# A hybrid decoder block on 8 cores: another order of the attention's units, squares on ScalarE, the reciprocals' product over 128 rows

## The chip, the cores and the metric

One Trainium2 chip, 8 cores, each running the same program on its own half of one batch row: 4096 tokens of its own and 2048 tokens before them (the halo), of which it needs keys and values only. The metric is the device time of the slowest core, in microseconds; smaller is better. The kernel before ran at 1793.55, 1798.75 and 1802.84 us.

The engines of a core are TensorE (PE: matmuls; its weight loads are listed apart, as PEld), VectorE (DVE), ScalarE (ACT), GpSimd (POOL) and SyncE (SP), which only starts transfers here. GpSimd starts transfers too, those that convert float32 to bfloat16 on the way among them.

## The reference

```python
hn = rms_norm(h, norm1_g);  proj = hn @ w_in             # q, k, v: 12 heads of 64; u, z: 4 groups of 64
for window, dilation in ((128, 1), (512, 4), (2048, 16)):
    # per residue class modulo `dilation`: a causal band of 129 keys, blocks of 128 queries
    scores = q @ k.T - slope * distance;  p = exp(scores - m);  l = sum(p)
    o = (p @ v) / l;  lse = m + log(l)
attn = sum over the three of softmax(lse) * o            # = (sum of p @ v) / (sum of l)
gmlp = gelu(u) * (tril(w_s) @ layer_norm(gelu(z)) + b_s) # chunks of 128 tokens
mixed = concat(rms_norm(attn), rms_norm(gmlp));  h = h + mixed @ w_out
h = h + square(relu(rms_norm(h) @ w_ff1)) @ w_ff2;       out = rms_norm(h)
```

The three dilations share one denominator, so a core adds three unnormalised products into one float32 accumulator and divides once, by multiplying with a reciprocal.

## The kernel before, in words

The order of all instructions is written out by hand, engine by engine; semaphores tie the engines together, and every engine works through its own list in order. Four phases follow each other.

**Projections.** 48 tiles of x (128 tokens) are loaded, normalised, transposed on TensorE and multiplied with the weights for the halo's keys, all values and the gMLP. Loop `J` goes over groups of four tiles. Values go to DRAM (`vs`), with a column block of ones beside them, so that a product with them gives the sum of the softmax as well.

**Attention.** A pass `P` (0 to 11) is one pair of heads for one half of the tokens (2048). It has 24 slots `k`, one unit each. A unit is 256 queries of both heads under one dilation: scores (`qk`, L1091, two per pair of slots and two slots ahead), `exp` (ScalarE, L1278), the product with the ALiBi table (`bias`, VectorE, L1521), the product with the values (`pv`, L1110), and the result taken out of PSUM into `acc`. Before, the unit of slot k is `(k // 8, k % 8)`: eight units of dilation 1, eight of 4, eight of 16. A unit of dilation 1 is copied into `acc`, by ScalarE for units 0, 2, 4, 6 (`ACT_UNITS`, L1285) and by VectorE for the others (L1552); those of dilation 4 and 16 are added by VectorE (L1554). The product of slot k writes PSUM bank 4 + k % 2, so it waits until slot k - 2 has been taken out (`unit_left`).

In the same slots TensorE fills in other work (`slot_parts`): in passes 0 to 10 the query and key projections of the next pass (`pj`, L1022, 8 matmuls of 512 columns over three slots, taken out by ScalarE, L1256 and L1259), and for each pass four products `rb` (L1030): the reciprocals of the sums, split into three bfloat16 terms, stand in the rows of `rt`, and a 0/1 matrix `bsel` spreads them over the 128 partitions. VectorE multiplies `acc` with the result into `att` (L1497). The sums themselves go to `dn` by DMA (`fetch_sums`, L805), VectorE takes reciprocals (L1558), GpSimd splits them (L813 to L823). The `rb` of pass Q stand at slots 19 and 22 of pass Q + 1 and 1 and 4 of pass Q + 2 (`RB_AT`), ahead of the `pj` part of the slot.

Pass 11 has no projection to fill in. There TensorE fills in the first tile of the next phase: sums of squares (`sm`, L1038), the output projection (`oa`, `og`, L1047, added to h by VectorE, L1485), the norm (ScalarE L1299 to L1303, VectorE L1505), transposes (`th`, L1053, taken out at L1489) and, in the last eight slots, the first tiles of the MLP.

**MLP.** Eight token tiles T of 512: `ff1` (L1067, 32 tiles f), relu (ScalarE, L1321), square (GpSimd, L845), `ff2` (L1143). The prologue of tile T + 1 is filled in between the `ff1` of T. The squares that `sm` sums are made by GpSimd (`square_attn`, L838): 8 instructions for T = 0 in pass 10, 8 for T = 1 at the end of pass 11.

**Transfers.** SP loads the values of the next pass into three tiles, one for each dilation, as soon as the pass before has used them up (`load_values`, L592 and L594, waiting on `pv_mm`): dilation 1 after slot 8, 4 after slot 16, 16 after the last. It also stores `att`, and loads `w_out` in 8 pieces in passes 7 to 9 (`load_wof`), which ScalarE scales into `wo` (`fold_gain`, L1292, three in pass 8, three in 9, two in 10). GpSimd converts the MLP weights from DRAM to DRAM (`cast_w1` L827, `cast_w2` L831): 1 MB read and 0.5 MB written each, two in every pass 0 to 10, four in pass 11, six in the MLP.

## Time and profile before

| | |
|---|---|
| three runs | 1793.55, 1798.75, 1802.84 us |
| profiled execution | 1793.56 us; span of its slowest core 1792.5 us, of the others 1775.9 to 1788.1 us |
| busy: PE, DVE, ACT, POOL | 1707.6, 798.8, 795.6, 516.9 us |
| PE matmuls of ff2 (L1143) and ff1 (L1067) | 443.3 and 442.2 us |
| PE: pj (L1022), pv (L1110), qk (L1091), rb (L1030) | 214.4, 179.1, 97.8, 19.0 us |
| ACT exp (L1278) | 280.1 us, 288 instructions |
| DVE bias (L1521), adds (L1554) | 208.9, 124.6 us |
| POOL squares of the attention (L838) | 66.0 us, 64 instructions |

The busy time of the page adds up what each engine did; that of matmuls is modelled, since they overlap each other. Where an engine is said to be idle, the page names what ended the idle time. The page is that of core 5, the slowest; the other cores run the same program.

### The profile page before, as it was taken

What the parts mean: (1) busy time and instruction counts of PE and PEld (TensorE: products, weight loads), DVE (VectorE), ACT (ScalarE), POOL (GpSimd) and SP (SyncE); (2) the same over time, 40 slices, a digit from 0 to 9 for tenths busy, and PEclk for the clock granted to TensorE, in tenths of its full rate; (3) what the DMA queues carried; (4) which work ended last, traced back from release to release, by engine and by line L of the source; (5) the groups of instructions that cost most, each with busy time, mean ns of one, the idle gap of its engine ahead of it and who ended that gap; (6) DMA issues with size and microseconds to landing.
All of it is one profiled execution on the core that took longest, in us unless ns stands there. A gap on an engine that the chain in (4) does not pass through costs nothing.

```text
span 1792.5 us, 33603 instructions; the slowest of 8 cores (1775.9 to 1792.5 us)
## 1 busy us (share of the span) xinstructions
PE 1707.6 (95%) x11508; PEld 892.7 (50%) x11508; DVE 798.8 (45%) x1114; ACT 795.6 (44%) x1409; POOL 516.9 (29%) x582
## 2 busy tenths in 40 slices
PE   3999999999999998789999999999999999999997
PEld 1555554665656565444444444444444444444443
DVE  3766662787888888844032042141241230230102
ACT  3766755887888886533033032132132231230311
POOL 2122222131122223165234133142152342240430
PEclk9999999999999999999999999999999999999999
DMA  9766647798888996777742653563455446426433
GB/s 229 198 169 178 163 124 190 179 208 180 210 198 210 240 233 173 208 202 181 253 165 88 242 193 112 189 247 115 172 207 188 157 150 226 162 106 223 151 112 113
DMA packets 157747, 324.53 MB, mean 181 GB/s; under 512 B 74752, under 2 KB 92416, under 8 KB 155664
## 3 DMA queue, kind: packets, MB, share of 16 engines
q1 hardware_dynamic: 144176, 283.54, 49.7%
q0 software_dynamic: 13408, 38.84, 12.2%
q8 instruction: 99, 1.62, 0.4%
q14 instruction: 64, 0.52, 0.1%
HBM read 297.25 MB, written 62.39 MB: 201 GB/s over the span
## 4 chain that ended last, share of the span: by engine, by line
PE 88%; DMA 5%; issue 3%; ACT 2%; DVE 1%; POOL 1%; SPq 0%; ACTq 0%; DVEq 0%; POOLq 0%
PE ps L1143 25%; PE ps L1067 24%; PE ps L1022 8%; PE ps L980 7%; PE ps L1110 6%; PE ps L1047 6%; PE ps L1091 4%; PE ps L955 3%; PE ps L971 2%; DMA xt<-x_own 2%; DMA vaug<-vs 1%; PE ps L936 1%; ACT P L1278 1%; DMA g2bc<-g_bc 1%; PE ps L1030 1%
## 5 line engine op out<-in xcount | busy, mean ns | idle before, releaser
L1143 PE MATMUL ps<-W2b,aT 128*128 128x512 bf16 x2048 | 443.3, 379 | 0.0
L1067 PE MATMUL ps<-hn2T,W1b 128*128 128x512 bf16 x1984 | 442.2, 380 | 0.0
L845 POOL TENSOR_TENSOR aT<-rl 128x512 bf16<-128x512 f32 x256 | 274.0, 1079 | 449.0 <-ACT rl L1321 448.1
L1143 PEld LDWEIGHTS ps<-W2b,aT 128*128 128x128 bf16 x2048 | 200.4, 98 | 241.6
L1278 ACT ACTIVATE P<-ps 128x1024 bf16<-128x1024 f32 x288 | 280.1, 1029 | 90.9 <-PE ps L1091 89.8
L1067 PEld LDWEIGHTS ps<-hn2T,W1b 128*128 128x128 bf16 x1984 | 193.2, 98 | 230.1 <-issue 2.1
L1321 ACT ACTIVATE rl<-ps 128x512 f32<-128x512 f32 x256 | 152.4, 598 | 305.8 <-PE ps L1067 267.9
L1563 DVE TENSOR_TENSOR h<-h,ps 128x512 f32<-128x512 f32 x64 | 44.0, 688 | 487.1 <-PE ps L1143 487.1
L1521 DVE TENSOR_TENSOR P<-P,wt 128x1024 bf16<-128x1024 bf16 x288 | 208.9, 728 | 67.1 <-ACT P L1278 63.4
L1327 ACT ACTIVATE junkc<-h 128x512 bf16<-128x512 f32 x64 | 40.4, 632 | 403.0 <-DVE h L1563 396.2
L1022 PE MATMUL ps<-hnT,wqk 128*128 128x512 bf16 x768 | 214.4, 386 | 1.8 <-issue 1.2
L1110 PEld LDWEIGHTS ps<-P,vaug 128*128 128x128 bf16 x1920 | 145.6, 99 | 99.3 <-issue 45.9
L1110 PE MATMUL ps<-P,vaug 128*128 128x128 bf16 (+1 forms) x1920 | 179.1, 233 | 13.5 <-DVE acc L1554 8.3
L1554 DVE TENSOR_TENSOR acc<-acc,ps 128x512 f32<-128x512 f32 x192 | 124.6, 681 | 6.8 <-PE ps L1110 6.7
L1047 PE MATMUL ps<-wo,mixT 128*128 128x512 bf16 x512 | 123.4, 384 | 4.2 <-DVE h L1485 2.6
L838 POOL TENSOR_TENSOR sq<-mixT 128x512 bf16<-128x512 bf16 x64 | 66.0, 1067 | 170.3 <-DMA mixT<-mixs 166.5
L1485 DVE SCALAR_TENSOR_TENSOR h<-ps,ra,h 128x512 f32<-128x512 f32 x64 | 48.0, 750 | 126.2 <-PE ps L1047 126.1
L1091 PE MATMUL ps<-qT,kT 64*128 64x128 bf16 (+1 forms) x1920 | 97.8, 237 | 6.0 <-issue 3.7
L980 PE MATMUL ps<-wkv,hnT 128*128 128x256 bf16 (+1 forms) x512 | 88.1, 326 | 0.0
L1022 PEld LDWEIGHTS ps<-hnT,wqk 128*128 128x128 bf16 x768 | 58.4, 98 | 51.1 <-issue 15.0
L1389 DVE SCALAR_TENSOR_TENSOR xs<-xt,rsA,g1bc 128x1024 bf16<-128x1024 f32 x48 | 67.0, 1397 | 31.7 <-ACT rsA L1199 31.7
L1047 PEld LDWEIGHTS ps<-wo,mixT 128*128 128x128 bf16 x512 | 49.1, 98 | 62.1 <-issue 8.5
(103 smaller groups left out, 1407.3 us busy)
## 6 DMA issues: line engine op xcount, KB each, us to landing
W2b<-w2s SPq DMA_DIRECT2D x128, 512.0 KB, 6.5
W1b<-w1s SPq DMA_DIRECT2D x62, 1024.0 KB, 8.7
vaug<-vs SPq DMA_DIRECT2D x12, 1536.0 KB, 9.4
xt<-x_own SPq DMA_DIRECT2D x32, 512.0 KB, 5.7
h<-x_res SPq DMA_DIRECT2D x32, 512.0 KB, 7.9
out<-ot SPq DMA_DIRECT2D x32, 512.0 KB, 5.9
vs<-vst SPq DMA_DIRECT2D x48, 288.0 KB, 3.1
vaug<-vs SPq DMA_DIRECT2D x12, 960.0 KB, 10.3
```

What stands on the lines that cost most here:

```text
L845: gp.tensor_tensor(out=aT[:, f, :], in0=rl[n % 2][:], in1=rl[n % 2][:], op=ALU.mult).then_inc(aT_done, 1)
L980: m = pe.matmul(ps[:, bk, 0:(q1 - q0) * 128].rearrange("p (q n) -> p q n", n=128), lhsT=x[:, c, :], rhs=wkv[:, 1, q0:q1, c, :], start=c == ...
L1022: i = pe.matmul(ps[:, bk, :], lhsT=wqk[P % 2][:, kk, c, :], rhs=src[:, c, t * 512:(t + 1) * 512], start=c == 0, stop=c == 7)
L1047: i = pe.matmul(ps[:, bk, :], lhsT=mixT[T % 2][:, c, b * 128:(b + 1) * 128], rhs=wo[:, c, half * 512:(half + 1) * 512], start=c == cs[0], ...
L1067: m = pe.matmul(ps[:, bk, :], lhsT=W1b[w1_buf(n)][:, c, cc * 128:(cc + 1) * 128], rhs=hn2T[T % 2][:, c, :], start=c == 0, stop=c == 7)
L1091: m = pe.matmul(ps[:, sA + hh, col:col + 128 * nq], lhsT=kv[psl, r, kb, :], rhs=queries(qT[P % 2][psl, :], d, r, qb - hb, nq), start=True, ...
L1110: m = pe.matmul(ps[:, 4 + U % 2, o:o + nq * 128], lhsT=vb[:, vid(d, r, kb), 64 * hh:64 * hh + 128], rhs=P2[U % 4][:, hh, col:col + 128 * n ...
L1143: m = pe.matmul(ps[:, blk, :], lhsT=aT[:, f, blk * 128:(blk + 1) * 128], rhs=W2b[n % NW2][:, cc, :], start=g == 0 and cc == 0, stop=g == 7 ...
L1278: act.activation(out=P2[U % 4][:], in_=ps[:, sA:sA + 2, :], func=AF.Exp).then_inc(exp_done, 1)
L1321: act.activation(out=rl[n % 2][:], in_=ps[:, bk, :], func=AF.Relu).then_inc(relu_done, 1)
L1521: v.tensor_tensor(out=pv4, in0=pv4, in1=wt[wb][:, :, pi, :].unsqueeze(2).broadcast_to([128, 2, 2, 256]), op=ALU.mult).then_inc(bias_done, 1)
L1554: v.tensor_tensor(out=dst, in0=dst, in1=src, op=ALU.add).then_inc(acc_done, 1)
```

## The change: what it does

- **Order of the units.** A table `ORDER` gives the unit of each slot: four of dilation 1, then dilation 4 and 1 by turns (the units 0, 2, 4, 6 of dilation 4), then the rest of 4, then 16. `SLOT_OF` is its inverse, and the buffers and semaphores count slots as before.
- **Copies.** ScalarE copies units 0, 2, 5, 7 of dilation 1 (slots 0, 2, 7, 11), and in pass 11 all eight.
- **Product of the reciprocals.** `bsel` gets 128 rows (122 of them zero) and stands beside the identity in one tile; `rt` is cleared once by GpSimd in pass 1; `rb` goes over 128 rows, and stands behind the other parts of its slot.
- **Squares.** Those for T = 0 (8 instructions, slots 9, 13, 17, 21 of passes 9 and 10) and T = 1 (8, behind the relus of f = 8 to 11) go to ScalarE, as `Square`. The `sm` of T = 1 moves from f = 8 to f = 12.
- **Casts.** Eight of 1.5 MB move into the projections (J = 4 to 11); passes 0 to 10 then have one each, passes 1, 4 and 7 a second.
- **Loads.** The values of dilation 1 are loaded after slot 12 instead of 8 (`PI_END`). In pass 7 they are issued ahead of `mixT` and of two pieces of `w_out`. `g2bc` is loaded behind two of the four residual tiles, not behind all four and the values of dilation 16.

```diff
-    ident_d = din("ident", [128, 128])
-    bsel_d = din("bsel", [6, 128])
+    ident_d = din("ident", [128, 256])
...
     def slot_parts(P, k):
         parts = []
-        if (P, k) in RB_AT:
-            parts.append((RB_AT[(P, k)], 0, 8))
...
             parts += [(it, 0, 8) for it in items]
+        if (P, k) in RB_AT:
+            parts.append((RB_AT[(P, k)], 0, 8))
         return parts
...
+    SQUARE_AT = {(9 + i // 4, 9 + 4 * (i % 4)): i for i in range(8)}
...
-            if f == 0 or (T == 0 and f == NF):
+            if (T > 0 and f == 0) or (T == 0 and f == NF + 4):
                 items.append(("sm", T + 1, 0, 0))
...
+    ORDER = [(0, 0), (0, 1), (0, 2), (0, 3), (1, 0), (0, 4), (1, 2), (0, 5), (1, 4), (0, 6), (1, 6), (0, 7),
+             (1, 1), (1, 3), (1, 5), (1, 7)] + [(2, u) for u in range(8)]
+    SLOT_OF = {pu: k for k, pu in enumerate(ORDER)}
+    PI_END = (12, 16, 24)
+
     def unit_ix(P, pi, u):
-        return P * 24 + pi * 8 + u
-
-    ACT_UNITS = (0, 2, 4, 6)
-    ACP_N = ticks([P * 24 + u for P in range(12) for u in ACT_UNITS])
+        return P * 24 + SLOT_OF[(pi, u)]
+
+    ACT_UNITS = (0, 2, 5, 7)
+    ACP_N = ticks([unit_ix(P, 0, u) for P in range(12) for u in (ACT_UNITS if P < 11 else range(8))])
...
-                sp.wait_ge(pv_mm, 24 * (P - 1) + 8 * (pi + 1))
+                sp.wait_ge(pv_mm, 24 * (P - 1) + PI_END[pi])
...
+            load_values(P + 1, 0)
             if P == 7:
                 sp.wait_ge(att_out, 96)
...
                 load_wof(1)
-            load_values(P + 1, 0)
...
-        for blk in range(4):
-            load_x(0, blk)
+        load_x(0, 0)
+        load_x(0, 1)
+        sp.dma_start(out=g2bc[:], in_=g2_d).then_inc(g2_in, 16)
+        load_x(0, 2)
+        load_x(0, 3)
         load_values(11, 2)
-        sp.dma_start(out=g2bc[:], in_=g2_d).then_inc(g2_in, 16)
...
+            if 4 <= J < 12:
+                cast_w1(*divmod(J - 4, 2))
...
                 if P == 1:
-                    gp.dma_start(out=bsel[0:6, :], in_=bsel_d).then_inc(bsel_in, 16)
+                    gp.memset(rt[:], 0.0).then_inc(fixed_done, 1)
+                    gp.wait_ge(fixed_done, 2)
                 split_reciprocals(P - 1)
             if P < 8:
-                for a in range(2):
-                    gp.wait_ge(bias_done, P * 24 + 12 + 4 * a)
-                    cast_w1(P, a)
-            if P == 10:
-                square_attn(0)
+                gp.wait_ge(bias_done, P * 24 + 12)
+                cast_w1(4 + P // 2, P % 2)
+                if P % 3 == 1:
+                    gp.wait_ge(bias_done, P * 24 + 16)
+                    cast_w2(P // 3)
             if 8 <= P < 11:
-                for a in range(2):
-                    gp.wait_ge(bias_done, P * 24 + 12 + 4 * a)
-                    cast_w2(2 * P - 16 + a)
+                gp.wait_ge(bias_done, P * 24 + 12)
+                cast_w2(P - 5)
...
-                gp.wait_ge(attn_done, 44)
-                square_attn(1)
...
-                i = pe.matmul(ps[:, bk, :], lhsT=bsel[0:6, :], rhs=rt[0:6, ch * 512:(ch + 1) * 512], start=True, stop=True)
+                i = pe.matmul(ps[:, bk, :], lhsT=bsel, rhs=rt[:, ch * 512:(ch + 1) * 512], start=True, stop=True)
...
         for n, (P, k) in enumerate(SLOTS):
             if n % 2 == 0:
                 for P1, k1 in SLOTS[n + 2:n + 4]:
-                    qk(P1, k1 // 8, k1 % 8)
+                    qk(P1, *ORDER[k1])
             for it, c0, c1 in slot_parts(P, k):
                 fill(it, c0, c1)
-            pv(P, k // 8, k % 8)
+            pv(P, *ORDER[k])
...
+        def square_rows(T, c):
+            if c == 0:
+                act.wait_ge(mixT_in[T % 2], 16)
+                if T > 0:
+                    act.wait_ge(fill_mm, FILL_IX[("sm", T - 1, 0, 0)] + 1)
+            act.activation(out=sq[:, c, :], in_=mixT[T % 2][:, c, :], func=AF.Square).then_inc(sqa_done, 1)
...
+            if (P, k) in SQUARE_AT:
+                square_rows(0, SQUARE_AT[(P, k)])
...
                 relu(T, f, f1_bank(f))
+                if T == 0 and f < NF + 4:
+                    square_rows(1, 2 * (f - NF))
+                    square_rows(1, 2 * (f - NF) + 1)
```

How this moves instructions, at three places. First TensorE, slot 4 of a pass, before: `ps8` is PSUM, `qT`, `kT` queries and keys, `hnT`, `wqk` the projection, `rt` the reciprocals, `P2` the weights of the softmax.

```order
L1091 MATMUL ps8<-qT0_78,kT0_77 128x256 x2
L1091 MATMUL ps8<-qT0_78,kT0_77 128x128 x2
L1030 MATMUL ps8<-rt_87,bsel_90 128x512
L1022 MATMUL ps8<-hnT1_70,wqk1_72 128x512 x3
L1110 MATMUL ps8<-P2_0_73,vaug0_83 128x256
```

The same place after the change.

```order
L1098 MATMUL ps8<-qT0_78,kT0_77 128x256 x2
L1098 MATMUL ps8<-qT0_78,kT0_77 128x128 x2
L1027 MATMUL ps8<-hnT1_70,wqk1_72 128x512 x3
L1034 MATMUL ps8<-rt_87,ident_bsel_43 128x512
L1117 MATMUL ps8<-P2_0_73,vaug1_84 128x256
```

The product of the reciprocals now follows the three matmuls of the projection, and the unit of slot 4 takes the values of dilation 4 (`vaug1`), whose load is therefore needed four slots earlier.

Next VectorE in the first slots of a pass, before: `P2` is the bias product, `att` the product with the reciprocals, `acc` what is taken out.

```order
L1521 TENSOR_TENSOR P2_0_73<-P2_0_73,wt0_79 128x1024
L1497 TENSOR_TENSOR att_91<-acc0_92,ps8 128x512
L1521 TENSOR_TENSOR P2_1_74<-P2_1_74,wt0_79 128x1024
L1554 TENSOR_TENSOR acc1_86<-acc1_86,ps8 128x2x32x8 x2
L1521 TENSOR_TENSOR P2_2_75<-P2_2_75,wt0_79 128x1024
L1521 TENSOR_TENSOR P2_3_76<-P2_3_76,wt0_79 128x1024
L1497 TENSOR_TENSOR att_91<-acc0_92,ps8 128x512
L1552 COPY acc0_92<-ps8 128x2x256
L1521 TENSOR_TENSOR P2_0_73<-P2_0_73,wt0_79 128x1024
L1521 TENSOR_TENSOR P2_1_74<-P2_1_74,wt0_79 128x1024
L1552 COPY acc0_92<-ps8 128x2x256
```

And after the change, from slot 3 on.

```order
L1572 COPY acc0_91<-ps8 128x2x256
L1540 TENSOR_TENSOR P2_2_75<-P2_2_75,wt0_79 128x1024
L1516 TENSOR_TENSOR att_90<-acc0_91,ps8 128x512
L1540 TENSOR_TENSOR P2_3_76<-P2_3_76,wt0_79 128x1024
L1574 TENSOR_TENSOR acc0_91<-acc0_91,ps8 128x2x32x8
L1572 COPY acc0_91<-ps8 128x2x256
L1540 TENSOR_TENSOR P2_0_73<-P2_0_73,wt0_79 128x1024
L1578 RECIPROCAL rdn_68<-dn_67 128x32
L1540 TENSOR_TENSOR P2_1_74<-P2_1_74,wt0_79 128x1024
L1574 TENSOR_TENSOR acc0_91<-acc0_91,ps8 128x2x32x8
```

In slots 4 to 6 VectorE now takes out every unit, where it took out every second one; from slot 12 on nothing changes.

Last GpSimd in pass 10, before: `rt` the rows of the reciprocals, `sq` the squares for T = 0, `w2s` the casts.

```order
L819 TENSOR_TENSOR rdt<-rr,rdt 128x32
L823 DMA rt<-rdt 1x64x32 x6
L838 TENSOR_TENSOR sq<-mixT_132 128x512 x8
L831 DMA w2s<-w_ff 128x2048 x2
L805 DMA dn<-acc_92 64x1x32
```

The same place after the change.

```order
L827 TENSOR_TENSOR rdt<-rr,rdt 128x32
L831 DMA rt<-rdt 1x64x32 x6
L839 DMA w2s<-w_ff 128x2048
L813 DMA dn<-acc_91 64x1x32
L814 DMA dn<-acc_91 64x1x32
```

The eight squares are gone from GpSimd, and one of the two casts.

## Rows read from the trace of the kernel before

**Rows 1.** The cores: span and mean granted TensorE clock.
```profile
core 1: 1775.9 us, clock 0.991
...
core 5: 1792.5 us, clock 0.988
```

**Rows 2.** Core 5 by stretches, passes 4, 9, 10, 11: length; PE, PEld, DVE, ACT, POOL; PEclk; DMA.
```profile
459.20:494.50 35.30, 34.50 (x388) 21.95 (x386) 30.41 (x50) 28.82 (x37) 8.19 (x17) 1.00 0.91 214
...
641.10:678.30 37.20, 35.28 (x389) 22.17 (x388) 30.73 (x50) 32.02 (x40) 8.94 (x18) 1.00 0.94 232
678.30:723.10 44.80, 36.82 (x421) 23.82 (x420) 38.42 (x49) 30.98 (x39) 16.43 (x25) 0.92 0.63 169
723.10:789.50 66.40, 54.85 (x488) 32.00 (x486) 50.84 (x72) 32.40 (x52) 25.21 (x33) 0.92 0.69 196
```

**Rows 3.** Timeline of core 5, middle of pass 10: start, us, what.
```profile
695.53 9.20 DVE L1521 TENSOR_TENSOR P<-P,wt 128x1024 bf16<-128x1024 bf16 x2
695.55 8.02 POOL L838 TENSOR_TENSOR sq<-mixT 128x512 bf16<-128x512 bf16 x8
...
705.48 1.01 PE L1110 MATMUL ps<-P,vaug 128*128 128x256 bf16 x6 [7.42 <-DVE acc L1554]
705.85 1.28 DVE L1521 TENSOR_TENSOR P<-P,wt 128x1024 bf16<-128x1024 bf16 x2
```

**Rows 4.** Timeline of core 5, PE: rb and its neighbours, and a run of ff1.
```profile
566.46 0.39 PE L1030 MATMUL ps<-rt,bsel 6*128 6x512 bf16 x1
566.78 0.82 PE L1022 MATMUL ps<-hnT,wqk 128*128 128x512 bf16 x3
...
908.78 13.97 PE L1067 MATMUL ps<-hn2T,W1b 128*128 128x512 bf16 x64
```

**Rows 5.** Waits of core 5's PE: total us, times, longest.
```profile
PE ps L1091 <- issue: 3.7, 2, 2.6
PE ps L1030 <- ACT kT L1259: 3.4, 9, 0.4
```

**Rows 6.** Timeline of core 5, ACT, DVE and PE: pass 11, start of the MLP.
```profile
737.10 0.20 ACT L1303 ACTIVATE r<-lnt 128x1 f32<-128x1 f32 x1
...
739.28 1.28 DVE L1505 SCALAR_TENSOR_TENSOR hn<-h,r,g2bc 128x1024 bf16<-128x1024 f32 x1 [3.26 <-DMA g2bc<-g_bc]
...
742.60 0.68 DVE L1552 COPY acc<-ps 128x512 f32<-128x512 f32 x1
743.20 0.68 DVE L1521 TENSOR_TENSOR P<-P,wt 128x1024 bf16<-128x1024 bf16 x1
...
779.05 0.60 ACT L1321 ACTIVATE rl<-ps 128x512 f32<-128x512 f32 x1 [4.15 <-POOL aT L845]
...
779.90 1.89 PE L1067 MATMUL ps<-hn2T,W1x 128*128 128x512 bf16 x8 [1.74 <-ACT rl L1321]
...
803.85 2.70 PE L1047 MATMUL ps<-wo,mixT 128*128 128x512 bf16 x8 [2.20 <-DVE h L1485]
```

**Rows 7.** Groups of core 5 by shape: busy us, mean ns, idle before.
```profile
L1327 ACT ACTIVATE junkc<-h 128x512 bf16<-128x512 f32 x64 | 40.4, 632 | 403.0 <-DVE h L1563 396.2 <-ACT junkc L1327 0.4
...
L1292 ACT ACTIVATE wo<-wof,gcol 128x1024 bf16<-128x1024 f32 x8 | 9.3, 1160 | 0.0
```

**Rows 8.** Core 1 by stretches, passes 8 and 10: columns as in rows 2.
```profile
592.70:629.00 36.30, 35.21 (x390) 22.10 (x389) 30.76 (x51) 32.25 (x41) 8.93 (x18) 1.00 0.96 243
...
665.20:711.00 45.80, 37.81 (x420) 24.31 (x419) 38.50 (x49) 31.00 (x39) 16.40 (x25) 0.89 0.62 171
```

**Rows 9.** Core 5's loads of values of dilation 1: all twelve, time to landing.
```profile
L592 SPq DMA_DIRECT2D vaug<-vs x12: 359/360/1534, 294.5 to 688.3; - x12
...
DMA to landing us min/median/max: 5.4/11.3/21.8
```

**Rows 10.** The same for dilations 4 and 16: all twenty-four.
```profile
L594 SPq DMA_DIRECT2D vaug<-vs x24: 359/360/12010, 297.0 to 722.6; - x24
...
DMA to landing us min/median/max: 7.0/9.9/19.5
```

68 lines of the change are left out of this document (34 added, 34 removed).

## The prediction

> **What bounds the kernel now.** I read the cores first [rows 1]: the profiled core 5 spans 1792.5 us, core 1 1775.9 us at nearly the same clock, with the same program; so some 16 us of the slowest core are chance, and every edit has to be sized on what all cores share. Then the stretches, one for each pass of the attention [rows 2]. An undisturbed pass (pass 4) takes 35.3 us, of which TensorE is busy 34.5, VectorE 30.4 and ScalarE 28.8. TensorE sets the pace there, with VectorE at 86%. Pass 9 takes 37.2 us with ScalarE at 32.0, pass 10 44.8 us. In pass 11 TensorE is busy 54.9 of 66.4 us, and VectorE 50.8: there VectorE hands on most of the work. Behind the first MLP tile the change moves nothing, so what can be won lies between 350 and 810 us.
>
> **The stall of pass 10.** The timeline shows it [rows 3]: two bias products of VectorE take 9.20 us, where two take 1.28 a little later. They start with the eight squares of GpSimd, 8.02 us in a row, and end behind them. TensorE stands 7.42 us, and its clock over the pass is 0.92. The squares leave GpSimd, so VectorE gets back 9.20 - 1.28 = 7.9 us. Core 1 confirms the size with other numbers [rows 8]: pass 10 takes 45.8 us there, pass 8, which has one ScalarE scaling more, 36.3, so 9.5 us more. I take 7.9; ends 7.4 (the wait of TensorE alone) and 9.5.
>
> The Trainium skill (SBUF — State Buffer, Who interferes with whom) says that a VectorE instruction with two SBUF inputs and a GpSimd instruction that reads SBUF exclude each other, and that the loser waits for one whole instruction of the other. The row shows more: the wait goes on over eight instructions. By the page's rule two bias products could lose only two squares, 2 us, and the total below would be 5.9 us smaller; by the rows it is all eight.
>
> **The product of the reciprocals.** From the start of an `rb` to that of the next matmul 566.78 - 566.46 = 0.32 us pass [rows 4], while 64 matmuls of the same 512 columns take 13.97 us, 0.22 each. The 0.10 between them is what the 6-row product costs beyond its columns; it has other rows than its neighbours, and after the change it has the same 128. There are 48. Six lie in pass 11, where VectorE sets the pace, so 42 x 0.10 = 4.2 us. Ends: nothing, if the gap is the next group's and not the rows', and 5.
>
> The Trainium skill (TensorE: Matmul & The Clock Gate, Why this matters for your kernels) says that a matmul over 32 rows takes the same time as one over 128, so that by it the 122 zero rows buy nothing and cost nothing. The sum would then be 4.2 us smaller.
>
> Beside that nine `rb` wait for ScalarE to take out a projection, 3.4 us in all [rows 5]: they stand ahead of the three matmuls of the slot and need the bank that was filled in the slot before the last. Behind them they come 3 x 0.22 = 0.65 us later, more than the longest wait, 0.4. So 3.4 us go. VectorE gets its `rb` 0.65 us later; it has 4.9 us to spare in a pass. Together 7.6 us, ends 2 and 9.
>
> **Pass 11 and the start of the MLP** [rows 6]. VectorE waits 3.26 us for `g2bc`, the norm it also needs was there at 737.10 + 0.20, and the multiplication began at 739.28: 1.9 us are the load's. It now goes ahead of two loads and of 1.5 MB of values, so it will be there. Four copies leave VectorE, where they stand 743.20 - 742.60 = 0.60 us apart from the next instruction: 2.4 us, as VectorE works nearly without a break over the first sixteen slots. ScalarE takes them at half load (32.4 of 66.4 us, rows 2). The squares for T = 1 leave GpSimd, which was late with its first squares of the MLP: a relu waited 4.15 us for it, and TensorE 1.74 us for the relu. Sum 6.0 us; ends 2 (another core waits less for `g2bc`, and TensorE has 54.9 us of work) and 8.
>
> At f = 12 TensorE waited 2.20 us for VectorE. Now the `sm` of T = 1 stands there; the last two of ScalarE's squares end a relu and two squares behind the matmuls, three instructions of some 0.6 us [rows 7], so TensorE waits 1.8 us for them instead. 0.4 us won; ends -1.5 and 2.
>
> **What ScalarE pays.** Eight squares for T = 0, four in pass 9 and four in 10. The trace has no such square; the nearest row is the one over 512 columns of h, 632 ns [rows 7], so 2.5 us in each pass. On ScalarE 3.5 us of scaling (three of 1160 ns, rows 7) made pass 8 of core 1 36.3 us long instead of about 35.3, so a microsecond of ScalarE costs 0.3 where there is room. With them pass 9 holds 32.0 + 2.5 = 34.5 us of ScalarE in 37.2, so I take the double of that share in pass 9 and a little less in 10: 1.8 us in all. Ends 1.3 and 5.0 (every microsecond felt).
>
> **The order of the units.** It moves no work between engines in passes 0 to 10 (four copies each, as before). ScalarE had four copies in eight slots, now in twelve; VectorE takes out every unit in slots 4 to 6. Over slots 4 to 10 that is 7 bias products, 6 units, one `rb` and a reciprocal, 15 instructions of at most 0.60 us: 9.0 us, where TensorE takes 7/24 x 35.3 = 10.3 us. So nothing for the order itself; ends -3 and +3 us.
>
> **Transfers.** The values of dilation 1 are loaded at slot 12 for slot 0 of the next pass, those of dilation 4 at slot 16 for slot 4: both have 12 slots, 12/24 x 35.3 = 17.6 us, where both had 16 slots, 23.5 us. They take 11.3 us in the median and up to 21.8 [rows 9], the others 9.9 and up to 19.5 [rows 10]. They also now start four slots apart instead of eight. Against that stands one cast of 1.5 MB in a pass instead of two, in most passes. I take 0; ends +2 (fewer gaps like that of 2.6 us inside a group of score matmuls, which no engine explains [rows 5]) and -4. The eight casts during the projections and the clearing of `rt` I put at 0, at worst -2.
>
> **Sum.** 7.9 + 7.6 + 6.0 + 0.4 - 1.8 = 20.1 us. The profiled execution took 1793.56 us, 1.1 more than its span: 1773.5 us. It is at the low end of the three runs shown; their median is 1798.75, 5.2 us above, and the change takes nothing from what sets them apart. So the forecast for the median is 1798.75 - 20.1 = 1778.7 us.
>
> **Rivals.**
> Only the large stall goes. If the 6-row product costs what 128 rows cost, if the squares are felt on ScalarE in full, and if pass 11 is held by TensorE's 54.9 us and its latencies, 7.9 + 3.4 + 2.0 - 5.0 = 8.3 us are left: 1790 us. For it speaks that VectorE and ScalarE are both above 80% in every pass; against it that each of the other gains has a row of its own. The page's rule on the port, under which the squares cost 2 us, would end at 1784.6 us by the same sum with the other gains whole; the rows speak so plainly against it that I give it 3 in 100.
>
> The values come late. If both loads of a pass landed like the slowest of before, 21.8 and 19.5 us, TensorE would wait 21.8 - 17.6 = 4.2 us at slot 0 or 1.9 at slot 4. In each of ten passes with 3 us it is 30 us against 20.1: 1809 us. It decides from a landing of 17.6 us on. For it: both loads now run together, and the engines are busy 91% of the time [rows 2]. Against it: the median is 6 us below the limit, and a fifth of the traffic is gone.
>
> More than the sum. If the gaps of chance come from the crowded DMA engines, fewer casts remove them on the slowest core as well: core 5 would come near core 1, up to 10 us more: 1768 us.
>
> The change doing nothing of what it says I can exclude but for the order of the units, which enters at 0.
>
> **How the numbers follow.** The forecast 0.52; only the large stall 0.24 with the page's rule in it; values late 0.08; more than the sum 0.12; small losses and gains that cancel, near 1797 us, 0.04. Within 0.5% (9 us; less can't be told from no change here) is above 1789.8 us and up to 1807.7: half of "only the large stall" (0.12), the cancelling ones and 0.02 of the late values, 0.18 together. Slower 0.06, faster 0.76. The forecast's own range, from its ends, is 1769 to 1787; for 8 in 10 I take in the 1790 us case and most of the better one: 1767 to 1792.
>
> **What would show it.** In the profile after: in pass 10 two bias products beside each other take 1.3 us, and the pass about 37 us; an `rb` is 0.22 us away from the next matmul, and no wait of it for ScalarE's `kT` is listed; an undisturbed pass takes 34.5 us instead of 35.3; pass 11 about 60 us with no wait for `g2bc`; at f = 12 of the first tile TensorE waits for ScalarE's square. Wrong would be: a wait of `pv` for `vaug` at slot 4 or 0 in many passes; passes 9 and 10 at 38 us or more with ScalarE without idle time; `rb` still 0.3 us apart.

## The result, and the profile after

The changed kernel takes 1791.94 us in the median of 13 runs (1786.33 to 1818.04), the kernel before, run beside it, 1798.75 us. The ratio is 0.9954 with a 95% interval of 0.9938 to 0.9971, so it is faster, by 6.8 us of medians. Medians here are over all executions, while ratios leave out those in which one half of the chip ran at a lower clock (one of these 13, at 1818.04 us). The forecast was 1778.7 us, 20.1 us won. The time lies just inside the upper end of the range given, 1767 to 1792, and two thirds of the forecast gain are missing.

The cores first, as [rows 1] did for before: time of each core from the first to the last instruction, and the clock granted to TensorE.

```profile
core 0: 1793.6 us, clock 0.987
core 1: 1777.2 us, clock 0.988
core 2: 1768.3 us, clock 0.995
core 3: 1784.5 us, clock 0.987
```

The mean over the eight cores fell only from 1782.9 to 1778.9 us. The quietest core was at 1775.9 us and is at 1767.4 (core 4). Core 1, which was at 1775.9, is at 1777.2, but there the end of pass 0 alone came 4.8 us later than before (351.2 us against 346.4), so its stretches say more than its whole span.

Then the stretches of core 1, which has no long gap before pass 11: an undisturbed pass, passes 9, 10 and 11 (length; PE, PEld, DVE, ACT, POOL busy; PEclk, DMA share, GB/s). The undisturbed one is pass 4. A pass is counted here from one fetch of the sums on GpSimd to the next, in all kernels alike.

```profile
457.20:492.90 35.70, 34.61 (x390) 22.21 (x388) 30.24 (x51) 29.25 (x37) 8.09 (x18) 1.00 0.82 211
636.00:673.10 37.10, 34.94 (x389) 22.09 (x388) 30.39 (x50) 33.61 (x44) 8.14 (x16) 1.00 0.80 220
673.10:709.90 36.80, 35.58 (x433) 23.44 (x432) 31.05 (x51) 33.21 (x46) 7.60 (x15) 1.00 0.68 191
709.90:775.10 65.20, 56.07 (x471) 32.16 (x466) 45.64 (x68) 36.83 (x60) 18.83 (x29) 0.97 0.79 216
```

Against [rows 2] and [rows 8], where pass 10 of core 1 took 45.8 us, it takes 36.8 now: the stall is gone. Pass 11 went from 70.2 us on this core to 65.2. But an undisturbed pass takes 35.6 us on every core, where before it took 35.25 and the forecast was 34.5. What TensorE waits for on core 1 between 346 and 800 us says why (us in total, times, longest):

```profile
PE ps L1117 <- DVE acc L1574: 10.3, 39, 0.4
PE ps L1060 <- DVE h L1504: 3.8, 3, 1.5
PE ps L1045 <- ACT sq L1299: 1.9, 1, 1.9
PE ps L1034 <- DMA rt<-rdt: 1.9, 1, 1.9
```

The first line is new. In the same stretch of before TensorE waited 8.3 us for accumulations, but 7.4 of them at once in pass 10, and only four times. Now it is 39 short waits, about four in each pass, 1.0 us a pass. The two last lines are the first MLP tile's. The waits for `kT` [rows 5] and for `g2bc` [rows 6] are not listed any more.

Where in a pass the new waits stand is seen in the timeline of core 1 in pass 3. `pv` of a slot waits until the unit two slots earlier has been taken out. The first five lines end with the `pv` of slot 6, which waits for the unit of slot 4:

```profile
426.96 0.69 DVE L1540 TENSOR_TENSOR P<-P,wt 128x1024 bf16<-128x1024 bf16 x1 [0.61 <-ACT P L1285]
427.57 0.68 DVE L1516 TENSOR_TENSOR att<-acc,ps 128x512 bf16<-128x512 f32 x1
428.17 0.68 DVE L1540 TENSOR_TENSOR P<-P,wt 128x1024 bf16<-128x1024 bf16 x1
428.77 0.68 DVE L1574 TENSOR_TENSOR acc<-acc,ps 128x512 f32<-128x512 f32 x1
429.60 0.60 PE L1117 MATMUL ps<-P,vaug 128*128 128x256 bf16 x6 [0.27 <-DVE acc L1574]
```

In slot 4 VectorE has the product of the reciprocals, a bias product and the unit itself, one behind the other. The other place is the `pv` of slot 14, which waits for the unit of slot 12:

```profile
437.02 0.59 ACT L1292 COPY acc<-ps 128x512 f32<-128x512 f32 x1 [0.66 <-PE ps L1117]
437.99 1.95 ACT L1285 ACTIVATE P<-ps 128x1024 bf16<-128x1024 f32 x2
439.13 0.69 DVE L1540 TENSOR_TENSOR P<-P,wt 128x1024 bf16<-128x1024 bf16 x1 [1.38 <-ACT P L1285]
440.65 1.28 DVE L1574 TENSOR_TENSOR acc<-acc,ps 128x512 f32<-128x512 f32 x2
441.48 0.60 PE L1117 MATMUL ps<-P,vaug 128*128 128x256 bf16 x6 [0.39 <-DVE acc L1574]
```

Here VectorE is not overloaded, it is idle for 1.38 us. ScalarE's copy of slot 11 stands in its list ahead of the next two exponentials and waits 0.66 us for the `pv` of slot 11. VectorE needs the exponentials for its bias product, which stands ahead of the unit of slot 12. The same happens with the copy of slot 7 and the `pv` of slot 10 (VectorE idle 1.00 us, TensorE 0.16). Over passes 1 to 10 core 1 waits 2.9 us at slot 6, 1.0 at slot 10, 3.4 at slot 14 and 1.6 at slot 0; the last was there in the sequential order too, as 1.1 us.

The product of the reciprocals, in the timeline of core 1's PE (start, us):

```profile
457.26 0.38 PE L1034 MATMUL ps<-rt,ident_bsel 128*128 128x512 bf16 x1
457.47 0.60 PE L1117 MATMUL ps<-P,vaug 128*128 128x256 bf16 x6
```

0.21 us to the next matmul, where [rows 4] had 0.32.

And on the slowest core, core 0, a wait for values that took at most 1.3 us on any core of before. SP's queue in pass 7, and TensorE in pass 8 (the number in brackets is the idle time before the row, and what ended it):

```profile
583.46 0.36 SPq L598 DMA_DIRECT2D vaug<-vs  x1
583.97 11.16 SPq L680 DMA_DIRECT2D mixT<-mixs  x1
595.18 1.41 SPq L628 DMA_DIRECT2D wof<-w_out  x2
596.68 6.59 SPq L600 DMA_DIRECT2D vaug<-vs  x2
...
617.58 1.01 PE L1117 MATMUL ps<-P,vaug 128*128 128x256 bf16 x6 [7.29 <-DMA vaug<-vs]
```

The values of dilation 4 (L600) stand behind the first tile's input (L680), whose issue alone held the queue for 11.16 us. On cores 3 and 5, which waited 7.6 and 6.4 us for values, the issues of L680 and L628 together took 11.7 and 9.7 us; on the other five cores, which waited 0.5 us at most, 3.7 to 10.8. Pass 8 takes 46.1 us on core 0, 46.3 on core 3 and 44.4 on core 5, against 36.5 on the undisturbed ones.

### The profile page after: what moved, and what is told of

Its sections match the earlier page's. It is cut to its first block, busy times and chain, and to the rows that moved or that the text cites. A ratio compares the mean times of both kernels' runs of the same rounds, so it can differ in the third digit from the quotient of the medians.

```text
span 1793.6 us, 33592 instructions; the slowest of 8 cores (1767.4 to 1793.6 us)
## 1 busy us (share of the span) xinstructions
PE 1705.6 (95%) x11508; PEld 894.0 (50%) x11508; DVE 782.5 (44%) x1110; ACT 802.3 (45%) x1429; POOL 497.5 (28%) x566
## 4 chain that ended last, share of the span: by engine, by line
PE 84%; DMA 5%; ACT 3%; issue 3%; DVE 3%; SPq 1%; POOL 0%; DVEq 0%; ACTq 0%; POOLq 0%
PE ps L1150 25%; PE ps L1074 24%; PE ps L985 6%; PE ps L1027 6%; PE ps L1117 6%; PE ps L1054 6%; PE ps L1098 3%; PE ps L960 3%; DMA xt<-x_own 2%; PE ps L976 2%; ACT P L1285 2%; DVE acc L1574 1%; DMA vaug<-vs 1%; PE ps L941 1%; DMA mixs<-gst 1%
## 5 line engine op out<-in xcount | busy, mean ns | idle before, releaser
L1540 DVE TENSOR_TENSOR P<-P,wt 128x1024 bf16<-128x1024 bf16 x288 | 196.9, 688 | 72.3 <-ACT P L1285 70.1
L845 POOL TENSOR_TENSOR sq<-mixT 128x512 bf16<-128x512 bf16 x48 | 48.2, 1042 | 155.7 <-DMA mixT<-mixs 155.7
L1098 PEld LDWEIGHTS ps<-qT,kT 64*128 64x128 bf16 x1920 | 68.8, 122 | 22.0 <-issue 6.8
```

The costliest lines, as they stand in the source:

```text
L1098: m = pe.matmul(ps[:, sA + hh, col:col + 128 * nq], lhsT=kv[psl, r, kb, :], rhs=queries(qT[P % 2][psl, :], d, r, qb - hb, nq), start=True, ...
L1540: v.tensor_tensor(out=pv4, in0=pv4, in1=wt[wb][:, :, pi, :].unsqueeze(2).broadcast_to([128, 2, 2, 256]), op=ALU.mult).then_inc(bias_done, 1)
```

## The experiments

Where no number is given, a pass below is an undisturbed one; the same program repeats them to 0.1 us on all cores, so one profile is enough for them. Times of whole executions scatter by some us, as the slowest of eight cores counts.

**The sequential order back.**

```diff
-    ORDER = [(0, 0), (0, 1), (0, 2), (0, 3), (1, 0), (0, 4), (1, 2), (0, 5), ...
+    ORDER = [(k // 8, k % 8) for k in range(24)]
-    PI_END = (12, 16, 24)
+    PI_END = (8, 16, 24)
-    ACT_UNITS = (0, 2, 5, 7)
+    ACT_UNITS = (0, 2, 4, 6)
-        sp.wait_ge(pv_mm, 276)
+        sp.wait_ge(pv_mm, 272)
```

> The changed kernel with the sequential order of the units back (all of dilation 1, then 4, then 16; ScalarE copies slots 0, 2, 4, 6), everything else of the change kept. Theory A, the order of the units is what the prediction sized wrongly: TensorE's 38 waits for VectorE's accumulations (10.2 us in the changed kernel) fall under 2 us, an undisturbed pass on core 1 goes from 35.55 us to 34.5 to 34.8, and the 7 us wait for the values of dilation 4 in pass 8 is gone since these loads have 16 slots again; in all 15 us less than the changed kernel, about 1777 us. Theory B, the product of the reciprocals behind the projections makes VectorE late, whatever the order: passes stay at 35.4 to 35.6 us with the same waits, and only pass 8 of some cores gains; about 1785 us.

Measured: 1776.28 us (median of 4; the three that the ratio counts took 1770.96, 1774.42 and 1778.13), ratio to before 0.9864, interval 0.9826 to 0.9902. The changed kernel has 0.9954. Core 1, an undisturbed pass, and two lines of what TensorE waits for in the same 454 us as above:

```profile
421.30:455.60 34.30, 34.11 (x389) 22.08 (x388) 30.59 (x50) 29.08 (x37) 8.08 (x17) 1.00 0.77 206
...
PE ps L1116 <- DVE acc L1573: 1.9, 10, 0.3
PE ps L1044 <- ACT sq L1298: 1.9, 1, 1.9
```

TensorE is busy 34.11 of 34.30 us. VectorE and ScalarE have the same busy time as with the changed order (30.24 and 29.25): the order costs no work, only waits. VectorE's longest idle time for an exponential in pass 3 is 0.60 us, where the changed order has 1.38. No core waits for `vaug`. Theory A holds, theory B falls. Without the order the kernel comes within 2.4 us of the forecast.

**The order alone, put into the kernel before.** The same `ORDER` and `PI_END` in the kernel before. `ACT_UNITS` has the same numbers too, but in this kernel they are slots, and in the changed one they are units: here ScalarE copies slots 0, 2, 5 and 7, there slots 0, 2, 7 and 11. So the run is the order with other copies of ScalarE, not quite the order of the change.

> The kernel before with the order of the units alone: dilation 1 and 4 by turns from the fifth slot on, ScalarE's four copies in slots 0, 2, 5 and 7, and the loads of values released at slots 12, 16 and 24; product of the reciprocals over 6 rows and ahead, squares on GpSimd, loads in SP's old sequence. Theory A (the order costs 1.25 us a pass, 35.55 against the 34.3 of the experiment that took it back): an undisturbed pass goes from 35.25 to 36.0 to 36.5 us, with waits of TensorE for accumulations of about 1 us in each pass, and the time is 8 to 14 us above that of before, near 1808 us, some 8 us more if the values of dilation 1 or 4 come late in pass 8. Rival, the order is harmful only together with the later product of the reciprocals: a pass stays at 35.25 us and the time within 4 us of that of before.

Measured: 1806.7 us (median of 10), ratio 1.0038 (1.0008 to 1.0068), slower than before; by the ratio 6.8 us, a little less than the 8 to 14 expected. Core 1's undisturbed pass:

```profile
457.10:493.10 36.00, 35.08 (x389) 22.06 (x388) 30.63 (x50) 29.23 (x38) 9.24 (x17) 1.00 0.76 209
```

36.0 us, at the lower edge of the 36.0 to 36.5 expected: the order costs 0.75 us a pass there and 1.25 us where the product of the reciprocals has been made cheaper. The rival falls, since the order is harmful by itself. With no copy of ScalarE in slot 11, TensorE has no such wait at slot 14; it waits at slot 8 instead, 4.1 us in ten passes, behind slot 6, where VectorE has the reciprocal and a unit.

**The product ahead of the projection again**, with 128 rows.

```diff
+        if (P, k) in RB_AT:
+            parts.append((RB_AT[(P, k)], 0, 8))
         if P < 11:
...
-        if (P, k) in RB_AT:
-            parts.append((RB_AT[(P, k)], 0, 8))
         return parts
```

> The changed kernel with the product of the reciprocals ahead of the projection's matmuls of its slot again, 128 rows kept. Theory A (order of the units): passes stay at 35.5 us or a little above, the waits for VectorE's accumulations stay near 1 us in a pass, and waits of the product for ScalarE's keys come back, about 3 us in all. Theory B (place of the product): the waits for accumulations shrink to a third, and a pass takes 35.0 us or less.

Measured: a pass takes 35.55 us as in the changed kernel; one profiled execution, 1789.0 us. Core 1:

```profile
PE ps L1117 <- DVE acc L1574: 6.6, 23, 0.4
PE ps L1034 <- ACT kT L1266: 3.2, 9, 0.4
```

3.2 us of waits for `kT` come back and 3.7 us of waits for accumulations go (those at slots 6 and 10; the 3.4 us at slot 14 stay). In this order moving the product changes only the name of the wait. So the place of the product is worth nothing in the changed order, and theory A stands for the passes.

**The product over 6 rows**, its place kept.

```diff
-  lhsT=bsel, rhs=rt[:, ch * 512:(ch + 1) * 512]
+  lhsT=ident_bsel[0:6, 128:256], rhs=rt[0:6, ch * 512:(ch + 1) * 512]
```

> The changed kernel with the product of the reciprocals over 6 rows instead of 128, its place kept. The prediction's step, 0.10 us for each product: the gap from a product to the next matmul goes from 0.21 back to 0.31 us, and a pass with four of them from 35.55 to 35.95 us, unless TensorE had that time as waiting anyway, then the waits for accumulations shrink by as much and the pass stays. The rival, 6 rows cost what 128 cost and the gap of before belonged to the matmul that followed: the gap stays 0.21 us and the pass 35.55 us.

Measured: passes of 36.0 us on all cores. Core 1:

```profile
457.60 0.39 PE L1034 MATMUL ps<-rt,ident_bsel 6*128 6x512 bf16 x1
457.92 0.62 PE L1117 MATMUL ps<-P,vaug 128*128 128x256 bf16 x6
```

0.32 us to the next matmul again, with another kind of matmul behind it than in [rows 4]. Four products cost 36.0 - 35.55 = 0.45 us, 0.11 each, against the 0.10 of the prediction. So the gap belongs to the product with its 6 rows, not to the matmul behind it.

**The loads of pass 7 behind both loads of values.**

```diff
             load_values(P + 1, 0)
-            if P == 7:
-                sp.dma_start(out=mixT[0][:], in_=mixs[0]).then_inc(mixT_in[0], 16)
-                load_wof(0)
-                load_wof(1)
...
             load_values(P + 1, 1)
+            if P == 7:
+                sp.dma_start(out=mixT[0][:], in_=mixs[0]).then_inc(mixT_in[0], 16)
+                load_wof(0)
+                load_wof(1)
```

> The changed kernel with the loads of the first MLP tile's input and of two blocks of the output weights in pass 7 queued behind both loads of values of pass 8, not between them. Theory: these loads hold SP's queue by their waits and their descriptors for 8 to 11 us, and the values of dilation 4 start too late; then the wait of 6.4 to 7.7 us in pass 8, seen on three of eight cores, is gone on all, pass 8 takes 36.5 us everywhere, and the slowest core gains 5 to 9 us: about 1785 us. Rival, the values land late by chance on crowded DMA engines: some cores still show a wait of several us in pass 8 or another pass, and the time stays within 3 us of the changed kernel's.

Measured: 1785.6 us (median of 6), ratio 0.9931 (0.9907 to 0.9954). SP's queue of core 0 in pass 7:

```profile
579.47 0.36 SPq L598 DMA_DIRECT2D vaug<-vs  x1
585.76 0.36 SPq L600 DMA_DIRECT2D vaug<-vs  x1
586.28 0.92 SPq L684 DMA_DIRECT2D mixT<-mixs  x1
```

No core waits for `vaug` between 570 and 670 us. With the old place of these loads and the changed order, waits for `vaug` of over 4 us in all, up to 9.6, appeared in every one of the eight further profiles, on one to three cores, not always the same ones. So the wait comes from the queue's order, and chance decides only which core has it; for the new place one profile speaks. The expectation of 36.5 us everywhere missed: cores 4 and 6 took 40.2 and 40.7 us in pass 8, waiting for an exponential and for "issue", not for values. The medians differ by 1791.9 - 1785.6 = 6.3 us, the ratios by 0.0023, 4.1 us, with intervals that overlap, so the gain of the whole execution is not clear of noise. In the mean over the eight cores passes 1 to 10 take 360.9 us, where the changed kernel took 363.0.

**ScalarE copies units 1, 3, 5 and 7**, changed order kept: `ACT_UNITS = (1, 3, 5, 7)`. These are numbers of units, and in the changed order they stand in slots 1, 3, 7 and 11, not 1, 3, 5 and 7 as the expectation says.

> The changed kernel with its order of the units, but ScalarE's four copies in slots 1, 3, 5 and 7 instead of 0, 2, 5 and 7, so that VectorE never has two units of dilation 1 or 4 in neighbouring slots before slot 8. Theory C, the loss comes from the two units of VectorE in slots 3 and 4, beside a product of the reciprocals in slot 4: the waits of TensorE for accumulations lose at least the 0.37 us at slot 6, and a pass takes 35.2 us or less. Theory D, it is the order itself, which leaves ScalarE without a copy in slots where VectorE has one, and exponentials that are bunched: the pass stays at 35.5 us or grows.

Measured: passes of 35.7 us, and on core 1

```profile
PE ps L1117 <- DVE acc L1574: 9.7, 36, 0.5
```

Theory C falls for slots 3 and 4: VectorE no longer has both units, and the waits stay. The rest of it was not put to the test, since VectorE still takes out slots 4, 5 and 6, and ScalarE still copies slots 7 and 11. The waits stand where they stood, 2.7 us at slot 6, 1.1 at slot 10 and 3.4 at slot 14. That leads to the next two runs.

**The sequential order with the copies in the odd slots**: the experiment with the sequential order, and `ACT_UNITS = (1, 3, 5, 7)` instead of `(0, 2, 4, 6)`. Nothing is mixed here, but VectorE takes out a unit in slot 4, where it has a product of the reciprocals, and in slot 6, where it has the reciprocal.

> The experiment with the sequential order, but ScalarE's copies in slots 1, 3, 5 and 7 instead of 0, 2, 4 and 6, so that VectorE has a unit, a product of the reciprocals in slot 4 and the reciprocal in slot 6 as in the changed kernel, without any mixing of dilations. Theory E: a pass goes from 34.3 to 35.0 us or more, with waits for accumulations of 0.5 us or more in each. Rival, the mixing of the dilations itself costs the time: it stays at 34.3 to 34.5 us.

Measured: a pass goes from 34.3 to 35.2 us on all cores, and core 1 shows

```profile
PE ps L1116 <- DVE acc L1571: 5.7, 18, 0.5
PE ps L1116 <- DVE acc L1573: 1.9, 10, 0.3
```

5.7 us of waits for copies (L1571), which the sequential order with even slots did not have. That is 0.9 us a pass without any mixing, so the rival falls. These waits stand at slot 6 (3.1 us in ten passes, behind slot 4 with its product and its unit, as in the changed order) and at slot 8 (2.3 us, behind slot 6; VectorE waits 0.78 us there for an exponential that stands behind ScalarE's copy of slot 5). Theory E holds for slot 4. The 0.9 us are not a share of the 1.25 us of the changed order, because the changed order has its other waits elsewhere, at slots 10 and 14.

**The products moved to slots 2 and 5, the reciprocal to 7**, changed order kept, so that they meet ScalarE's copies. In fact ScalarE copies slots 2 and 7, but not slot 5, whose unit stays with VectorE; the expectation has that wrong.

> The changed kernel with its order of the units, but the products of the reciprocals of slots 1 and 4 moved to 2 and 5 and VectorE's reciprocal from slot 6 to 7, which are slots where ScalarE takes out the unit. Theory E, a pass is long because VectorE has in slots 4 and 6 both a unit of dilation 4 (which ScalarE cannot take) and a product or a reciprocal: TensorE's waits for accumulations fall by half or more and a pass goes from 35.55 to 35.0 us or less. Theory F, it is ScalarE that falls behind over the whole pass with its exponentials, whatever VectorE has in these slots: 35.5 us and the same waits.

Measured: passes of 37.8 us, a miss for both theories. Core 1:

```profile
PE ps L1027 <- DVE att L1516: 23.0, 20, 1.4
PE ps L1117 <- DVE acc L1574: 7.6, 31, 0.4
```

The products now stand right ahead of the start of the next projection group, which needs the bank they fill: twenty waits of 1.2 us. The waits for accumulations fell by a quarter, not by half: those at slot 6 are gone, and those at slots 10 and 14 stay, 1.4 and 3.4 us. The run built a new wait and doesn't decide between E and F by its time.

**The second tile's squares on ScalarE in pass 11.**

```diff
-            if (T > 0 and f == 0) or (T == 0 and f == NF + 4):
+            if f == 0 or (T == 0 and f == NF):
...
+            if P == 11 and 9 <= k < 17:
+                square_rows(1, k - 9)
...
-                if T == 0 and f < NF + 4:
-                    square_rows(1, 2 * (f - NF))
-                    square_rows(1, 2 * (f - NF) + 1)
```

> The changed kernel with ScalarE's eight squares of the second MLP tile in slots 9 to 16 of pass 11 instead of behind the relus of the first feed-forward steps, and their sum on TensorE at the first step of the MLP again, not the fifth. Theory: the wait of 1.9 us for the squares goes, the relus are no longer behind squares, so GpSimd is earlier with the split of the reciprocals and the wait of 1.9 us for rt shrinks; from the last accumulation to the first second-layer matmul 60 to 62 us instead of 65.2 on core 1, pass 11 the same within 1 us. Rival: pass 11 is as full for ScalarE as for VectorE, and what is won behind is lost there: the sum of both stretches stays within 1.5 us.

Measured from the end of pass 10, on core 1: the last value matmul of pass 11 comes after 61.2 us (changed kernel 59.2, before 63.4), the first matmul of the second layer after 124.1 us (changed kernel 125.1, before 125.1). The median over the eight cores is 124.0 us, against 125.9 in the changed kernel and 126.8 before. On core 1 two of the three microseconds won at the start of the MLP are lost in pass 11, and the sum of both stretches moves by 1.1 us, within the rival's 1.5; by the medians it is 1.9. The wait for the squares is gone. The wait of 1.9 us for `rt` is still there: `rt` lands 20.0 us after the end of pass 11 instead of 21.9, but TensorE comes for it earlier by as much.

**The second tile's squares back on GpSimd**, eight in a row in pass 11.

```diff
                 cast_w2(9)
+                for c in range(8):
+                    gp.tensor_tensor(out=sq[:, c, :], in0=mixT[1][:, c, :], in1=mixT[1][:, c, :], op=ALU.mult).then_inc(sqa_done, 1)
...
-                    square_rows(1, 2 * (f - NF))
-                    square_rows(1, 2 * (f - NF) + 1)
```

> The changed kernel with the eight squares of the second MLP tile back on GpSimd in pass 11, and their sum at the first step of the MLP, all else kept. The prediction's step gave 1.7 us of pass 11 to their leaving GpSimd, and nearly nothing to what ScalarE then does behind the relus. What the trace after suggests is that they cost 4 to 5 us there: pass 11 goes from 65.2 to 65.2 to 67.0 us, and the stretch behind it, 60.0 us, back to 55 to 56, together 2 to 4 us won on core 1 (125.2 us now), and nothing else moves. Rival, VectorE's products stand still beside the squares again as in pass 10 of before: pass 11 grows by 4 us or more and nothing is won.

Measured: pass 11 takes 75.8 us, the stretch behind it 53.7, together 129.5 against 125.2, all on core 1:

```profile
739.37 8.02 POOL L851 TENSOR_TENSOR sq<-mixT 128x512 bf16<-128x512 bf16 x8
739.52 8.42 DVE L1544 TENSOR_TENSOR P<-P,wt 128x1024 bf16<-128x1024 bf16 x1
```

The rival holds: one bias product is held for the whole row of squares.

**The first tile's squares back on GpSimd** in pass 10, behind the split of the reciprocals.

```diff
-    SQUARE_AT = {(9 + i // 4, 9 + 4 * (i % 4)): i for i in range(8)}
+    SQUARE_AT = {}
...
+            if P == 10:
+                for c in range(8):
+                    gp.tensor_tensor(out=sq[:, c, :], in0=mixT[0][:, c, :], in1=mixT[0][:, c, :], op=ALU.mult).then_inc(sqa_done, 1)
```

> The changed kernel with the eight squares of the first MLP tile back on GpSimd in pass 10, in a row as before, all else kept. Theory of the prediction: two bias products of VectorE stand some 9 us, TensorE 7 us, and pass 10 goes from 36.8 to 45 us or more, while ScalarE's relief gives pass 9 back 0.5 to 0.9 us of 37.1 and pass 10 as much. Rival, the stall of pass 10 needed the rest of the old schedule (two casts in the pass, the old order) and GpSimd's squares alone cost 2 us, as one instruction at a time would: pass 10 at 37 to 39 us.

Measured: pass 10 takes 45.5 us on core 1 instead of 36.8, pass 9 36.2 instead of 37.1. Core 1:

```profile
686.97 9.02 DVE L1547 TENSOR_TENSOR P<-P,wt 128x1024 bf16<-128x1024 bf16 x1 [0.20 <-ACT P L1292]
687.42 8.02 POOL L850 TENSOR_TENSOR sq<-mixT 128x512 bf16<-128x512 bf16 x8
```

The bias product began 0.45 us ahead of the first square and was held all the same. The stall returns whole, with one cast in the pass and the new order. Core 0 alone took 38.1 us: there eight squares took 9.94 us and the longest pair of bias products 2.77. Four squares on ScalarE cost 0.9 us in pass 9.

**The same with a wait ahead of each square**, so that bias products can come between: `gp.wait_ge(bias_done, 243 + 2 * c)`.

> The experiment with the first tile's squares on GpSimd in pass 10, but each square released by two further bias products of VectorE (the 3rd to the 17th of the pass), not eight in a row. There one bias product took 9.02 us beside 8.02 us of squares and pass 10 was 44 to 46 us. Theory, a bias product that meets the squares is held until GpSimd pauses, so that with a pause behind every square it is held for one square of 1.0 us at most: the longest bias product takes 2 us or less, and pass 10 is 37 to 39 us. Rival, the stall is a price of each square in full, paced or not: eight delays of 1 us on VectorE, with pass 10 above 42 us.

Measured: pass 10 takes 38.0 us on four cores and 41.7 on the other four. Core 1 and core 3:

```profile
690.82 5.64 DVE L1548 TENSOR_TENSOR P<-P,wt 128x1024 bf16<-128x1024 bf16 x2 [1.06 <-ACT P L1293]
689.28 6.03 POOL L851 TENSOR_TENSOR sq<-mixT 128x512 bf16<-128x512 bf16 x6
```

```profile
691.65 9.93 POOL L851 TENSOR_TENSOR sq<-mixT 128x512 bf16<-128x512 bf16 x8
696.90 2.78 DVE L1548 TENSOR_TENSOR P<-P,wt 128x1024 bf16<-128x1024 bf16 x2
```

GpSimd came so late that six squares were released at once, and on core 1 they held two bias products for 5.64 us; the three other cores with 41.7 us show the same pair with 5.64 or 5.65. On core 3 all eight ran in a row, took 9.93 us instead of 8.02, and VectorE's pairs 2.78 us at most, as on the other three with 38.0 us: there the two engines took turns. The stall is thus no fixed price of a square, and it ends with the row of squares where it comes. Core 0 of the experiment before took turns without any waits between the squares, so the waits are not what brings them about. What decides between turns and a full stall is open.

**The three causes taken away together**: the sequential order, the loads of pass 7 late, the second tile's squares in pass 11.

> The experiment with the sequential order, and with it the loads of pass 7 behind both loads of values and the squares of the second tile in pass 11. The three causes add up: against the experiment with the sequential order alone (1776.3 us) 3 to 4 us less at the start of the MLP, nothing from the loads, as the values had 16 slots already: 1772 to 1774 us. Rival, the start of the MLP is bound elsewhere and the loads cost nothing: 1776 us.

Measured: 1774.46 us (median of 4), ratio 0.9868 (0.9809 to 0.9927), against 0.9864 for the sequential order alone: no difference can be told. Of the 3 to 4 us at the start of the MLP 1.4 came, in the mean over the cores (125.5 us from the end of pass 10 to the second layer, against 126.9). Core 1, without a gap, spans 1755.4 us.

**The same with the additional casts in passes 1, 3 and 5** instead of 1, 4 and 7.

> The combination (sequential order, loads of pass 7 late, second tile's squares in pass 11) with the three additional casts of second-layer weights in passes 1, 3 and 5 instead of 1, 4 and 7, which leaves pass 7 one cast beside its loads. In the combination pass 7 took 34.3 to 37.3 us on the eight cores, other passes 34.3. Theory, the gaps that no engine explains come from crowded DMA engines in pass 7: its mean over the cores falls from 35.7 to below 35 us, and the slowest core gains 1 to 3 us, 1772 us. Rival, chance that moves elsewhere: 1774 us again.

Measured: 1771.3 us (median of 4), ratio 0.9891 (0.9865 to 0.9917); the kernel before took 1792.88 us beside it, less than beside the other runs, so the ratio counts and not the time. Pass 7 takes 34.3 to 38.5 us, 35.9 in the mean over the cores, where the combination had 35.7. The theory falls: the gaps of pass 7 do not come from the cast moved away. The ratio's interval overlaps those of the two kernels above; all three beat both kernels of the case, and which of them is best is not settled.

**The second tile's squares on GpSimd in pass 11, each released by one more bias product**, in the kernel just named.

> The same combination with the casts moved, but the second tile's eight squares on GpSimd in pass 11, each released by one further bias product. With eight in a row there pass 11 took 75.8 us and the stretch behind it 53.7 (core 1). Theory of the pause: pass 11 at 66 to 68 us and 54 to 55 us behind it, 121 to 123 us together, against 124.2 us with these squares on ScalarE. Rival, each square costs VectorE its microsecond in pass 11, where VectorE sets the pace: pass 11 at 72 us or more.

Measured: pass 11 takes 72.4 us on core 1 and the stretch behind it 57.0, so 129.4 us: as bad as eight in a row. Core 1:

```profile
707.30 3.06 POOL L851 TENSOR_TENSOR sq<-mixT 128x512 bf16<-128x512 bf16 x3
...
707.33 4.12 DVE L1528 SCALAR_TENSOR_TENSOR hn<-h,r,g2bc 128x1024 bf16<-128x1024 f32 x1 [1.34 <-ACT r L1324]
```

Three squares went at once and held a normalisation of VectorE for 4.12 us, where it takes 1.28 elsewhere, and TensorE waited 4.79 us for VectorE behind it. The single squares behind them held nothing of VectorE for long. The forecast of the pass failed; for single squares the theory of the pause is not contradicted.

## Why the prediction was wrong, by its own steps

**The order of the units: the step that failed.** It was put at 0, ends -3 and +3 us. From the start of pass 1 to the end of pass 10 core 1 takes 364.6 us before, 358.7 in the changed kernel and 348.4 in the combination with the order taken back, which has no gap there: the order costs 10.3 us, far outside its ends. In the mean over the eight cores these passes take 367.0 us before, 363.0 in the changed kernel and 350.8 with the sequential order alone: 12.2 us, with the late values of pass 8 in them.

The working compared sums: 9.0 us of VectorE in 10.3 us of TensorE over slots 4 to 10. That compares throughput, but the units have only two banks, so TensorE waits as soon as one unit is taken out late, whatever the sum. The rows show two ways in which that happens. In slot 4 VectorE has a product of the reciprocals; before, ScalarE had the copy there, and now there stands a unit of dilation 4, which VectorE must add itself (2.9 us at slot 6 in ten passes; the run with the sequential order and odd slots has the same wait, 3.1 us). And ScalarE's copies, which the prediction counted as spread over twelve slots instead of eight, came to stand in slots 7 and 11, ahead of the exponentials that VectorE needs next (1.0 us at slot 10, 3.4 at slot 14). The wait at slot 14 is 3.4 us in the runs with the product ahead, over 6 rows, moved, or with other units for ScalarE, all of which copy slot 11 on ScalarE. In the kernel before, in both sequential orders and in the order alone, which do not, it is there at most once beside the stall of pass 10. No run moves these two copies away and keeps all else, so this second way is read from the timelines, and how the whole cost divides between the two stays open.

**Transfers: the mechanism was named, place and size were not.** They were put at 0, ends +2 and -4. The values of dilation 4 came late in one pass, not in ten, behind two loads on the same queue that the prediction did not follow: 6.4 to 7.6 us of waiting on three cores, one of them the slowest. With the later queue place the median is 6.3 us lower, by the ratios 4.1, not clear of noise, and the waits are gone in its profile. The median landing was rightly called harmless for the other passes.

**The stall of pass 10: right.** Forecast 7.9 us, ends 7.4 and 9.5. Putting the squares back costs 45.5 - 36.8 = 8.7 us. By the rule of the Trainium skill (SBUF — State Buffer, Who interferes with whom) the loser waits for one whole instruction. Here one bias product was held 9.02 us beside eight squares and 8.42 in another run, so for a row without pauses the measurement decides against that reading. Where the engines took turns, the pairs of at most 2.78 us are near what that rule gives.

**The product of the reciprocals: right, but hidden.** Forecast 0.10 us for each row effect and 3.4 us for the place, 0.76 us in a pass with four. The gap is 0.11 us by the 6-row run, and in the sequential order a pass falls from 35.25 to 34.3 us, 0.95. In the changed order only the row effect is felt, since the waits for accumulations take the rest. The Trainium skill's rule that 32 rows cost what 128 cost (TensorE: Matmul & The Clock Gate, Why this matters for your kernels) was carried over to 6 rows there, and for them it did not hold: the next matmul starts 0.32 us later behind 6 rows and 0.21 behind 128. No run has 32.

**ScalarE's squares: right in the one pass measured.** 1.8 us were forecast for both passes; pass 9 pays 37.1 - 36.2 = 0.9.

**Pass 11 and the start of the MLP: met in pass 11, mostly given back behind.** 6.0 us were forecast in pass 11, from rows of core 5. There the last value matmul comes 65.1 - 59.2 = 5.9 us earlier. Core 1, which had no wait for `g2bc` before, gains 63.4 - 59.2 = 4.2 us. 0.4 us were forecast for f = 12; instead the whole way to the second layer on core 1 is as long as before, 125.1 us. Of the 4.2 us given back there, 1.93 are the wait for ScalarE's squares, which was forecast at 1.8, and 1.92 a wait for `rt` that the prediction did not have. Behind it the granted clock is 0.66 for some 6 us, and a product of the reciprocals and 16 matmuls take 5.6 us instead of 3.7 (the run with the squares in pass 11 has the same wait and keeps its clock at 1.00). Against that the old wait for VectorE is gone, but on this core it was 1.0 us and not the 2.2 of core 5. On the eight cores the wait for the squares is 1.9 us everywhere and that for `rt` 0.7 to 2.6.

**The sum.** In the mean over the eight cores 4.0 us were won: 4.0 in passes 1 to 10 and 1.2 from there to the second layer, against 1.2 lost ahead of and behind these stretches. On core 1 passes 1 to 10 gained 5.9 us, of which the steps give 16.2 for stall, product and squares (13.7 forecast) and -10.3 for the order. On the slowest core, which sets the time, the late values come on top, 7.3 us in the profiled execution. That 1791.9 us still lies inside the range is luck: its upper end was set for the rival "only the large stall goes", 1790 us, and that rival had the cause wrong, since the product's gain was real and was eaten by the order. One of its reasons was misread too: ScalarE is not above 80% busy in every pass, by [rows 2] it is at 69% in pass 10 and 49% in pass 11.

## What to carry to other kernels

Where two engines drain a ring of two banks, look at each slot, not at sums: whoever has an extra instruction in a slot should not also take out that slot's unit. A copy that waits for its matmul should not stand ahead of work that the other engine needs next. An order that is free in work cost 1.25 us in each pass. When a load is moved ahead or behind on a queue, follow everything between it and its user, and in how many passes. A gain in front of a latency chain counts only where the chain ends.
